# A decoder layer whose mixing work is woven between expert groups: halved TensorE steps and a new order of parts

**Profiler page.** One profiled execution on the slowest core, in us unless ns is written; L12 is line 12 of the kernel. 1 busy time (PEld: TensorE's weight loads), 2 busy tenths in 40 slices (PEclk: granted clock), 3 DMA queues, 4 the chain that ended last, 5 costly groups with the idle time before them and its releaser, 6 DMA issues.

```text
span 3297.9 us, 36582 instructions
## 1 busy us (share of the span) xinstructions
PE 2285.6 (69%) x10624; PEld 1240.8 (38%) x10624; DVE 2183.1 (66%) x5201; ACT 807.7 (24%) x2952; POOL 1163.0 (35%) x1028
## 2 busy tenths in 40 slices
PE   8988458787677557788777566877867555555554
PEld 7877224554444223554534133544534201001000
DVE  2226787765568887756477878765567987756444
ACT  2001133222222224222222223322222222222222
POOL 0000333333344333434334433433333444445542
PEclk9999778999888778899978787999988877776777
DMA  4342899999999998999999998999999999999997
GB/s 167 115 153 87 346 375 383 420 421 421 400 418 409 409 382 345 421 421 421 418 395 421 407 412 348 407 421 421 419 396 421 382 421 421 413 420 406 422 421 320
DMA packets 170565, 1238.93 MB, mean 376 GB/s; under 512 B 18928, under 2 KB 19056, under 8 KB 20208
## 3 DMA queue, kind: packets, MB, share of 16 engines
q0 software_dynamic: 147456, 1073.81, 79.1%
q1 hardware_dynamic: 21744, 158.44, 12.1%
q10 hardware_dynamic: 1152, 4.19, 0.3%
HBM read 1232.17 MB, written 4.19 MB: 375 GB/s over the span
## 4 chain that ended last, share of the span: by engine, by line
DMA 39%; PE 24%; DVE 19%; issue 12%; ACT 4%; POOL 2%; DVEq 0%; POOLq 0%; ACTq 0%; SPq 0%
DMA rows<-rows_dram,expert 38%; PE ps L666 10%; PE ps L525 8%; DVE rows L1046 5%; POOL rows L344 2%; PE ps L520 2%; PE ps L630 2%; DVE rest L711 1%; PE ps L617 1%; DMA weights<-weights_dram 1%; DVE laid L991 1%; ACT diag L454 1%; DVE onehot L918 1%; DVE onehot L923 1%; DVE part_e L925 1%
## 5 line engine op out<-in xcount | busy, mean ns | idle before, releaser
L344 POOL DMA_INDIRECT rows<-rows_dram,expert x1024 | 1162.8, 1136 | 2099.5 <-PE ps L666 1476.2
L1046 DVE CUSTOM_DVE_ANT_0 rows<-rows,laid 128x1024 f32<-128x1024 f32 x1024 | 1227.0, 1224 | 730.5 <-DMA rows<-rows_dram,expert 702.0
L666 PE MATMUL ps<-rows,diag 128*32 128x512 f32 x4096 | 1088.2, 748 | 815.4 <-ACT diag L454 815.0
L666 PEld LDWEIGHTS ps<-rows,diag 128*32 128x32 f32 x4096 | 205.0, 125 | 1556.0 <-ACT diag L454 1121.4
L525 PE MATMUL ps<-xT,weights 128*128 128x256 f32 x2880 | 665.5, 391 | 32.0 <-DMA weights<-weights_dram 11.4
L525 PEld LDWEIGHTS ps<-xT,weights 128*128 128x128 f32 x2880 | 556.5, 196 | 187.7 <-issue 88.5
L444 ACT ACTIVATE hact<-hdot 128x2 f32<-128x2 f32 x512 | 103.9, 203 | 1882.5 <-DVE hdot L1046 1882.0
L454 ACT ACTIVATE diag<-const,hact 128x32 f32<-128x32 f32 x1024 | 272.8, 313 | 59.2 <-PE ps L666 43.0
L447 ACT ACTIVATE hact<-hact,gate 128x1 f32<-128x1 f32 x1024 | 245.6, 286 | 16.8
L630 PE MATMUL ps<-weights,merged 128*128 128x128 f32 x1024 | 125.2, 287 | 18.3 <-DVE merged L854 18.3
L520 PEld LDWEIGHTS ps<-weights,xT 128*128 128x128 f32 x1152 | 130.8, 192 | 14.6 <-issue 14.3
(11 more groups left out here) (140 smaller groups left out, 1392.8 us busy)
## 6 DMA issues: line engine op xcount, KB each, us to landing
weights<-weights_dram SPq DMA_DIRECT2D x140, 1024.0 KB, 9.0
rows<-rows_dram,expert POOLq DMA_INDIRECT x1024, 16.1
xT<-xT_dram SPq DMA_DIRECT2D x4, 1024.0 KB, 6.9
x1n<-xn_dram SPq DMA_DIRECT2D x4, 1024.0 KB, 13.4
out_dram<-x ACTq DMA_DIRECT2D x8, 512.0 KB, 8.5
par<-par_dram SPq DMA_DIRECT2D x1, 2308.0 KB, 15.1
const<-const_dram SPq DMA_DIRECT2D x1, 730.0 KB, 8.3
keys<-keys_dram SPq DMA_DIRECT2D x1, 128.0 KB, 14.9
```

What stands on the lines that cost most here:

```text
L344: pool.indirect_dma_start(out=rows[:, buf].rearrange("p a d -> p (a d)"), out_offset=None, in_=rows_d, in_offset=bass.IndirectOffsetOnAxis ...
L666: last = pe.matmul(acc[quadrant((s0 + i) % NQ), t, n * 512:n * 512 + 512], diag[:, g % 2, i, :], rows[:, buffer(g, i), 1, n * 512:n * 512 ...
L1046: ins = dve.tensor_tensor_reduce(rows[:, buf, 0, :], rows[:, buf, 0, :], laid[:, first + i, :], 1.0, 0.0, ALU.mult, ALU.add, hdot[:, g % D ...
```

**Old kernel.**

| what | value |
|---|---|
| time, median of 3 runs | 3298.54 us (3293.65 to 3300.14) |
| profiled execution: its own time, its span | 3299.97 us, 3297.9 us |
| TensorE matmuls, busy | 2285.6 us (69%) |
| VectorE, busy | 2183.1 us (66%) |
| ScalarE, busy | 807.7 us (24%) |
| GpSimd, busy | 1163.0 us (35%) |
| bytes moved, mean | 1238.93 MB, 376 GB/s |
| the expert gathers among them | 1073.81 MB |
| mean granted clock of TensorE | 0.85 |

**Computes.**

```python
def layer(x):                                   # B=1, S=1024, D=1024
    q_a, k_a, v_a, q_r, k_r, v_r, g_r, gate_a, gate_b = split(x @ w_in)
    attn = sliding_window_attention(q_a, k_a, v_a, sinks)      # window 128, ALiBi
    ret = group_norm(retention(q_r, k_r, v_r)) * silu(g_r)
    merged = sigmoid(gate_a) * (attn @ w_attn) + sigmoid(gate_b) * (ret @ w_ret)
    x = layer_norm(alpha * x + merged @ w_out)
    # PEER
    q = (x @ w_query)                           # 8 heads x 2 halves x 128
    half_vals, half_idx = top_k(q . sub_keys, 16)              # of 128 keys, each half
    top_scores, top_pos = top_k(half_vals[0] + half_vals[1], 16)   # of 256 sums
    experts, gates = half_idx pairs at top_pos, softmax(top_scores)
    y = sum_k gates_k * gelu(down[experts_k] . x) * up[experts_k]
    return layer_norm(alpha * x + y)
```

**Modification.** The list of parts gets another order: in attention, input projections stand between a score part and the parts that need its result; gate `m + 1` now stands directly ahead of branch `m`; query `h + 1` ahead of halves `h`, with `queryT` in two buffers. On TensorE a projection, gate, branch, output, query, ret_scores or ret_out part is done in two steps, each with its own place in the effort table, and `up` of a group may come between them; the former lead of TensorE (`AHEAD`) is gone. ScalarE runs the parts one group later than before, ahead of its tail part (VectorE was already one group behind). Exponents (`exp`) and the combining of halves (`combine`) become parts of their own, the tail's parts come every second group in place of every third, and the efforts are new. No arithmetic is added or removed.

```diff
 PARTS = (
-    [("kv",), ("qa", 0), ("qa", 1), ("scores", 0, 0), ("probs", 0, 0), ("qr", 0),
-     ("turn", 0, 0), ("scores", 0, 1), ("probs", 0, 1), ("qr", 1), ("pv", 0, 0), ("turn", 0, 1), ("scores", 1, 0),
...
+    [("kv",), ("qa", 0), ("qa", 1), ("scores", 0, 0), ("qr", 0), ("exp", 0, 0), ("probs", 0, 0), ("qr", 1),
+     ("turn", 0, 0), ("scores", 0, 1), ("kr", 0), ("pv", 0, 0), ("exp", 0, 1), ("probs", 0, 1), ("kr", 1),
...
-     ("ret_turn", 0), ("ret_out", 1), ("gate", 1), ("ret_turn", 1)]
-    + [p for m in range(0, KD, 2)
-       for p in ([("gate", m), ("gate", m + 1)] if m else []) + [("branch", m), ("branch", m + 1)]]
-    + [("out", n) for n in range(4)] + [("norm", 0), ("norm", 1), ("x1turn", 0), ("x1turn", 1)]
-    + [p for h in range(PH) for p in [("query", h), ("halves", h)] + ([("pick", 0, h // 2)] if h % 2 else [])]
+     ("ret_turn", 0), ("ret_out", 1), ("gate", 1), ("ret_turn", 1), ("branch", 0)]
+    + [p for m in range(1, KD) for p in ([("gate", m + 1)] if m + 1 < KD else []) + [("branch", m)]]
+    + [("out", n) for n in range(4)] + [("norm", 0), ("norm", 1), ("x1turn", 0), ("x1turn", 1), ("query", 0)]
+    + [p for h in range(PH) for p in ([("query", h + 1)] if h + 1 < PH else []) + [("halves", h), ("combine", h)]
+       + ([("pick", 0, h // 2)] if h % 2 else [])]
     + [("softmax", 0), ("gates", 0), ("publish",)]
 )
-TAIL_AT = [HEAD + 3 * n for n in range(len(TAIL))]
+TAIL_AT = [HEAD + 2 * n for n in range(len(TAIL))]
 MIX_START = 9
-AHEAD = 3
-_EFFORT = dict.fromkeys(("kv", "qa", "qr", "kr", "vr", "gr", "gate", "out", "query"), 5) | dict.fromkeys(
-    ("branch", "ret_out", "norm"), 3) | dict.fromkeys(("scores", "halves", "pick"), 2)
+_EFFORT = {"kv": 5, "qa": 5, ..., "branch": 3, "ret_out": 4, ...}
+_EFFORT |= {("scores", 0, 0): 8, ..., ("branch", 0): 8, ("out", 0): 11, ("x1turn", 0): 6, ("x1turn", 1): 4, ("query", 0): 9, ("halves", 0): 5}
+STEPS = {kind: 2 for kind in ("kv", "qa", "qr", "kr", "vr", "gr", "gate", "out", "query", "branch", "ret_out", "ret_scores")}
+TENSOR_EFFORT = [end - (end - begin) * (n - 1 - i) / n for part, begin, end in zip(PARTS, [0, *EFFORT], EFFORT)
+                 for n in [STEPS.get(part[0], 1)] for i in range(n)]
...
-        queryT = attnT[:, 0:2, :]
+        queryT = attnT[:, :, :].rearrange("p (h a) n -> p h a n", h=2)
...
                 for g in range(HEAD, GROUPS):
                     weigh(b, g)                       # ScalarE
+                    if mix:
+                        spread(g - 1, mix, done)
                     if g in TAIL_AT:
                         next(tail)
-                    if mix:
-                        spread(g, mix, done)
...
                                     last = pe.matmul(bank[:, u * NT:u * NT + NT], w[:, u, k, :], xT[:, k, :],
                                                      start=k == 0, stop=k == KD - 1)
+                            if u == 0:
+                                yield
                         last.then_inc(bank_full, 1)
...
                 for g in range(HEAD, GROUPS):
                     if mix:
-                        spread(g, mix, done, ahead=True)
+                        spread(g, mix, done, TENSOR_EFFORT)
                     up(b, g - 1)
```

More of the change, by code:

```diff
@@ L56 @@
 PARTS = (
-    [("kv",), ("qa", 0), ("qa", 1), ("scores", 0, 0), ("probs", 0, 0), ("qr", 0),
-     ("turn", 0, 0), ("scores", 0, 1), ("probs", 0, 1), ("qr", 1), ("pv", 0, 0), ("turn", 0, 1), ("scores", 1, 0),
-     ("probs", 1, 0), ("kr", 0), ("pv", 0, 1), ("turn", 1, 0), ("scores", 1, 1), ("probs", 1, 1), ("kr", 1),
-     ("pv", 1, 0), ("turn", 1, 1), ("vr", 0), ("pv", 1, 1), ("vr", 1),
-     ("gr", 0), ("ret_scores", 0), ("gr", 1), ("ret_out", 0), ("ret_scores", 1), ("gate", 0),
-     ("ret_turn", 0), ("ret_out", 1), ("gate", 1), ("ret_turn", 1)]
@@ L63 @@
-    + [p for m in range(0, KD, 2)
-       for p in ([("gate", m), ("gate", m + 1)] if m else []) + [("branch", m), ("branch", m + 1)]]
-    + [("out", n) for n in range(4)] + [("norm", 0), ("norm", 1), ("x1turn", 0), ("x1turn", 1)]
-    + [p for h in range(PH) for p in [("query", h), ("halves", h)] + ([("pick", 0, h // 2)] if h % 2 else [])]
+    [("kv",), ("qa", 0), ("qa", 1), ("scores", 0, 0), ("qr", 0), ("exp", 0, 0), ("probs", 0, 0), ("qr", 1),
+     ("turn", 0, 0), ("scores", 0, 1), ("kr", 0), ("pv", 0, 0), ("exp", 0, 1), ("probs", 0, 1), ("kr", 1),
+     ("turn", 0, 1), ("scores", 1, 0), ("vr", 0), ("pv", 0, 1), ("exp", 1, 0), ("probs", 1, 0), ("vr", 1),
+     ("turn", 1, 0), ("scores", 1, 1), ("exp", 1, 1), ("pv", 1, 0), ("probs", 1, 1), ("turn", 1, 1), ("gr", 0),
+     ("pv", 1, 1), ("ret_scores", 0), ("gr", 1), ("ret_out", 0), ("ret_scores", 1), ("gate", 0),
+     ("ret_turn", 0), ("ret_out", 1), ("gate", 1), ("ret_turn", 1), ("branch", 0)]
@@ L67 @@
+    + [p for m in range(1, KD) for p in ([("gate", m + 1)] if m + 1 < KD else []) + [("branch", m)]]
+    + [("out", n) for n in range(4)] + [("norm", 0), ("norm", 1), ("x1turn", 0), ("x1turn", 1), ("query", 0)]
+    + [p for h in range(PH) for p in ([("query", h + 1)] if h + 1 < PH else []) + [("halves", h), ("combine", h)]
+       + ([("pick", 0, h // 2)] if h % 2 else [])]
     + [("softmax", 0), ("gates", 0), ("publish",)]
 )
-TAIL = tuple([p for h in range(PH) for p in [("rank", h)] + ([("pick", 1, h // 2)] if h % 2 else [])] + [("softmax", 1), ("gates", 1)])
+TAIL = tuple([p for h in range(PH) for p in [("rank", h), ("combine", h)] + ([("pick", 1, h // 2)] if h % 2 else [])]
+             + [("softmax", 1), ("gates", 1)])
@@ L71 @@
 HEAD = 5
-TAIL_AT = [HEAD + 3 * n for n in range(len(TAIL))]
+TAIL_AT = [HEAD + 2 * n for n in range(len(TAIL))]
 MIX_START = 9
-AHEAD = 3
 MIX_END = GROUPS - 7
-_EFFORT = dict.fromkeys(("kv", "qa", "qr", "kr", "vr", "gr", "gate", "out", "query"), 5) | dict.fromkeys(
-    ("branch", "ret_out", "norm"), 3) | dict.fromkeys(("scores", "halves", "pick"), 2)
-EFFORT = np.cumsum([_EFFORT.get(p[0], 1) for p in PARTS]).tolist()
+_EFFORT = {"kv": 5, "qa": 5, "qr": 5, "kr": 5, "vr": 5, "gr": 5, "gate": 5, "out": 5, "query": 5, "branch": 3, "ret_out": 4,
+           "ret_turn": 2, "ret_scores": 2, "scores": 2, "exp": 2, "probs": 2, "norm": 4, "halves": 3, "combine": 2, "pick": 2}
@@ new lines, with vector_group @@
+_EFFORT |= {("scores", 0, 0): 8, ("turn", 0, 0): 2, ("turn", 0, 1): 2, ("turn", 1, 0): 3, ("turn", 1, 1): 6, ("pv", 1, 1): 3,
+            ("ret_scores", 0): 3, ("ret_out", 0): 8, ("ret_turn", 0): 4, ("ret_turn", 1): 4, ("branch", 0): 8, ("out", 0): 11,
+            ("x1turn", 0): 6, ("x1turn", 1): 4, ("query", 0): 9, ("halves", 0): 5}
+EFFORT = np.cumsum([_EFFORT.get(p, _EFFORT.get(p[0], 1)) for p in PARTS]).tolist()
+def vector_group(part):
+    share = next(g for g in range(GROUPS) if EFFORT[PARTS.index(part)] * (MIX_END - MIX_START) <= EFFORT[-1] * (g - MIX_START + 1))
+    return share + 1
@@ L81 @@
+assert TAIL_AT[TAIL.index(("rank", 3))] < vector_group(("vr", 0)) and TAIL_AT[TAIL.index(("rank", 7))] < vector_group(("gr", 0))
+STEPS = {kind: 2 for kind in ("kv", "qa", "qr", "kr", "vr", "gr", "gate", "out", "query", "branch", "ret_out", "ret_scores")}
+TENSOR_EFFORT = [end - (end - begin) * (n - 1 - i) / n for part, begin, end in zip(PARTS, [0, *EFFORT], EFFORT)
+                 for n in [STEPS.get(part[0], 1)] for i in range(n)]
 PAIRS = [p for p in PARTS if p[0] in ("kv", "qa", "qr", "kr", "vr", "gr", "gate", "out", "query")
@@ L88 @@
 for _p in PARTS:
-    _n = {"scores": 2, "turn": 2, "ret_scores": 2, "ret_out": 2, "x1turn": 2, "norm": 0, "rank": 0, "pick": 0, "softmax": 0, "gates": 0, "probs": 0, "publish": 0}
+    _n = {"scores": 2, "turn": 2, "ret_scores": 2, "ret_out": 2, "x1turn": 2, "norm": 0, "rank": 0, "pick": 0, "combine": 0, "softmax": 0, "gates": 0, "exp": 0, "probs": 0, "publish": 0}
     USES += [(*_p, i) for i in range(_n.get(_p[0], 1))]
@@ L287, in settle, with spread @@
             eng.sem_inc(passed[eng is pool_engine], 1)
-        def spread(g, mix, done, ahead=False):
+        def spread(g, mix, done, efforts=EFFORT):
             share = EFFORT[-1] * (g - MIX_START + 1) / (MIX_END - MIX_START)
-            goal = sum(effort <= share for effort in EFFORT)
-            if ahead:
-                goal = max(goal, min(AHEAD, (g - MIX_START) // 2 + AHEAD + 1))
+            goal = sum(effort <= share for effort in efforts)
             while done[0] < goal:
@@ L372, in mixer @@
                              P ** -0.5 if kind == "qr" else 1.0)
-                    elif kind == "scores":
+                    elif kind == "exp":
                         c, h = pos
@@ L432, in mixer @@
                     elif kind == "query":
-                        copy(queryT[:, :, :].rearrange("p a n -> p (a n)"), (*part, 0), b)
+                        copy(queryT[:, pos[0] % 2].rearrange("p a n -> p (a n)"), (*part, 0), b)
                     elif kind == "softmax":
@@ L618, in mixer @@
                                                  src[:, k, :], start=k == 0, stop=k == 3)
```

(20 more changed lines are left out.)

**After the run.** Slower: a run takes 3.0% more time than it did.

The changed kernel takes 3395.65 us (median of 4 runs, 3394.82 to 3399.24) against 3297.92 us before (4 runs). The ratio is 1.0297, with a 95% interval of 1.0282 to 1.0313: 98 us slower. The profiled execution took a span of 3393.8 us.

A forecast was written before the change was run, and what follows sets the result against it. Gathers were taken to bound the kernel from slice 5 on, so only bandwidth dips and block 0 could change: 3298.5 - 45 (loop) + 12 (block 0: 20 lost, 8 saved) = 3266 us, range 3228 to 3306.

The forecast's parts named there:

- late weights: Gates 3 to 7: weights land after TensorE needs them; forecast at 20 us in block 0, against 11.4 us of waits before.
- the mechanism: Block 0: weights of gates 3, 5 and 7 load into the buffer the preceding branch empties, about 5.5 us each.
- the credit of 8 us: Block 0: queries ahead of halves save up to 0.69 us per head, attention's round trips a few us; about 8 us.
- the failed step: Loop: halved parts, projections inside attention's round trips and ranking cut in two win back 45 us of about 81.
- the loop's late weights: Slower ending: late weights stop TensorE with additions queued, up to 18.2 us nine times, giving 3335 us; slower by over 0.2%: 0.15.
- the expected 45 us: Loop, where mixing and gathers overlap: the gain estimated as a good half of 81 us of bandwidth shortfall.

**Why the prediction was wrong.**

**Main cause.** The new order of gates and branches makes gates 3 to 7 wait for their own weights (in the loop gate 4 finds them landed). The weights of gates 3, 5 and 7 go into the buffer that the branch just ahead of them empties, and those of gates 4 and 6 have only one branch to hide behind. With a third buffer for weights, order untouched (and 1 MB less loaded at the start), the kernel took 3300.3 us in place of 3395.7; with gates and branches put back in pairs, 3305.3. By the ratios to the kernel before (1.0297 against 1.0016 with the pairs put back) late weights are worth about 93 of the 98 us: some 29 in block 0 and some 64 in the three loop passes.

**Block 0: the mechanism was right, its sum too small.** The prediction gave the late weights of gates 3, 5 and 7 about 5.5 us each and those of gates 4 and 6 2 us each, 20 us in all. The trace shows 4.9 to 5.0 and 1.4 to 1.5 us, 17.8 us in all; but behind each long gap a gate took 9.9 to 10.2 us in place of 7.1. The granted clock is 0.83 in a stretch of 15 us around one such gap (153 to 168 us) and 0.52 in the 4 us behind it where the gate runs (166 to 170 us), so part of the gate ran at 1.2 GHz. That is 9.0 us over the three gates, which the sum left out; the stage grew by 27.8 us. The Trainium skill, "TensorE: Matmul & The Clock Gate", Part 1, says that "the default state is throttled, and activity releases the throttle"; the 9.9 us after 5.0 us of idling agree with it.

**Block 0: the credit of 8 us was a loss.** The prediction let queries ahead of halves, and projections inside attention's round trips, save 8 us. Branch 0 started 7.4 us later (145.2 against 137.9), with a wait of TensorE of 4.6 us for attention's probabilities among it. In the ranking stage TensorE was quicker per head (7.8 against 8.75 us), but the first part `halves` (a head's scores against the keys) came behind two queries in place of one (16.0 us behind the first query's start in place of 10.4). There VectorE, busy 16 of 20 us, is what ends the stage; starting later it ended later, by 4.7 us from the output projection's start to the first gather. Net, block 0 cost 40 us where 12 were forecast.

**The loop: the failed step.** The prediction subtracted 45 us for halved steps, projections inside the round trips and ranking cut in two, and put the loop's late weights at nothing in its sum; it left them to a sentence on how it might end slower, with 3335 us and nine waits of at most 18.2 us. Both terms failed. Late weights cost the loop some 64 us, in 12 waits of 4 to 8.6 us, 82.8 us together, and in the loop the changed kernel lost 58 us net. And without late weights the loop gained little: with the pairs put back, 3305.3 - 3299.7 = +6 us, of which block 0 has +10.8 (357.5 against 346.7), so 5 us gained in the loop. With the third buffer, and with the pairs put back and whole steps, block 0 had +13 and the total was within 2 us of the kernel before, so some 11 to 15 us were gained in the loop. That is at most a third of the 45.

Where did the expected 45 us go? Counting every stretch of 40 us under 421 GB/s behind the start of the gathers, and leaving out the last stretch of the span, the kernel before falls short by 94 us and the one with the pairs put back by 88. The dips moved. Two stretches each of the kernel before and of the one with the pairs put back, in attention and where the block's end is deepest (start:end, length; busy us and instructions of TensorE, weight loads, VectorE, ScalarE, GpSimd; granted clock, DMA share, GB/s): first the kernel before,

```profile
1280.00:1320.00 40.00, 32.04 (x136) 17.74 (x136) 30.01 (x74) 19.35 (x61) 11.05 (x11) 0.84 0.79 305
...
2600.00:2620.00 20.00, 8.01 (x22) 1.49 (x24) 18.88 (x55) 5.92 (x16) 4.07 (x4) 0.66 0.78 323
```

and then the kernel with the pairs put back:

```profile
1280.00:1320.00 40.00, 29.98 (x181) 18.02 (x180) 29.66 (x77) 15.30 (x50) 13.55 (x11) 0.87 0.89 344
...
2620.00:2640.00 20.00, 10.70 (x40) 2.29 (x40) 19.80 (x34) 6.46 (x27) 9.66 (x8) 0.76 0.46 163
```

Attention's dip is shallower (305 to 344 GB/s), and the dip at LayerNorm is gone (880 to 920 us: 380 before, 420 now), but at the block's end, where halves, combine, pick and the dealing of the experts now lie closer together, the bandwidth falls to 163 GB/s with VectorE busy 19.8 of 20 us. The kernel before has a dip there too, its deepest 323 GB/s; from 2560 to 2640 us it falls short of 421 GB/s by 8 us, the one with the pairs put back by 21. TensorE is busy 10.7 us in the deepest stretch, and from 2570 to 2640 us it waits 37.4 us for ScalarE's diagonals and ScalarE 44.8 us for VectorE's dot products (28.9 and 40.7 us before): TensorE's parts are not what the additions wait for, so cutting them in two doesn't help there. With whole steps the kernel of put-back pairs took 3299.6 us, 4 to 6 less than with halved steps. That the efforts, and not another part of the reordering, moved that dip is read from the trace only; no run isolates it.

**Why the same waits cost nothing in one kernel and 60 us in another.** With the new order alone in the kernel before, TensorE waited 45 us for weights in the loop and the time rose by block 0's 26 us only. What differs is the efforts, the table that says how many groups pass until a part comes due. An estimate from the traces: a gate takes 7.2 us, a branch 3.8, an addition 1.84. A group moves 2.1 MB and a gate and a branch load 1.57 MB; at 421 GB/s that is 5.0 us a group and 3.7 us of weights. With the old efforts (3.67 groups for a gate and a branch) the transfers take 22.0 us and TensorE 17.8: 4.2 us to spare. With the new (2.64 groups) it is 16.9 against 15.9: 1.0 us. The traces bear the estimate out. From branch 0 to branch 7 of the first pass TensorE is busy 116.6 of 143.7 us in the kernel before (671.8 to 815.5 us) and 102.6 of 105.8 us in the one with the new efforts and the pairs put back (694.8 to 800.6 us). The gathers run at 421 GB/s in both, but TensorE has 27 us free in the one and 3 us in the other; for the stage's six gates 2 to 7 the estimate gives 25 and 6 us. Over gates 2 to 7 of three passes, 18 gates, the waits are 45 / 18 = 2.5 us a gate with the old efforts, and 82.8 / 18 = 4.6 in the changed kernel, so the first are hidden and the second not. Smaller efforts for gates and branches, with the new order and whole steps, lost 46 us more than the order alone (3372.1 us, with 81 us of waits in the loop), as that says.

But it doesn't say all: the changed kernel with whole steps has the same budget by the estimate (with the pairs put back, TensorE has 6 us free in that stage in place of 3) and 3.8 us of waits a gate, and by the ratios (1.0138 against 1.0004 with the pairs put back) lost only 44 us to them, 25 of them in block 0, where with halved steps it is 93. Halved steps start a gate's first half about a group earlier, nearer to the branch whose buffer its weights need, and the loop's waits rise from 68 to 83 us. The timelines show one more difference, which the estimate leaves out: additions of two groups that stand in a row take 1.94 us together, one alone 1.91, so a backlog is made good at half its price. Between branch 0 and branch 7 of the first pass such a pair stands 6 times with the order alone, 4 times with smaller efforts beside it, 3 times in the changed kernel with whole steps and once with halved steps; the bandwidth of that stage is 414, 375, 388 and 354 GB/s. No run isolates this, and why 15 us more of waiting cost over 40 us of time stays open.

**What to carry to other kernels.**

Before reordering parts that stream through a small ring of buffers, write down for each load which part must end before it may start and how much work lies between that end and its user; a load that takes 9 us to land (the median here) needs that much work there. A wait costs only what the engine has no slack for: compute, for each stage, the engine's work against the transfers' time, since a denser schedule can turn harmless waits into lost time. And ask of a dip which engine is full in it, before cutting another engine's work into smaller pieces.

**What the runs showed of the hardware.**

A gap of 5 us on TensorE cost another 2.9 us in the part behind it (9.91 in place of 7.07 us for 32 matmuls, granted clock 0.52 from 166 to 170 us in place of 1.00), so that an exposed load of 1 MB cost 8 us with only weights moving, and in the loop, beside the gathers, up to 8.6 us of waiting, plus 2.5 (6.20 in place of 3.72 us for half a gate). A gap of 1.4 us cost next to nothing behind it (7.17 us). Two groups' additions in a row (16 matmuls, the two groups in different quadrants by the kernel's code) took 1.94 us where one group's 8 took 1.91.
